# Dilated attention: whole key blocks multiplied once for two units, half-filled key blocks turned in pairs

## What was changed

With dilations 1 and 4, the half-filled blocks of two neighbouring units are written side by side into one 128-wide tile (`prob` has three tiles for two units instead of four), which is turned once. The block that both units fill is multiplied once, with 128 columns (two units) in place of two times 64. A half-filled block becomes a product of 64 rows for each head. The half products of even units use rows 64 to 127, those of odd units rows 0 to 63; the odd ones wait on a new semaphore `upper` for the even ones. In the slots in the middle of a pass with dilations 1 and 4 the order is now: `values` of step k - 1 (whole blocks, even halves), `turns` of k, `late_values` of k - 1 (odd halves), `scores` of k + 2. The two memsets of `prob` and their semaphore go; copies of the second bank have 256 columns.

```diff
--- before.py
+++ after.py
@@ -2750,11 +2750,22 @@
     def cfg(a):
         return (1, 0, 2)[a % N_CFG]
 
+    def whole_of(c, k):
+
+        return [(u, dict(units[c][u][3])[(u + 1) % 2]) for u in range(BU * k, BU * k + BU)]
+
+    def half_of(c, u):
+
+        return dict(units[c][u][3]).get(u % 2)
+
     def blocks_of(c, k):
-        return [(BU * k + i, j, v) for i in range(BU) for j, v in units[c][BU * k + i][3]]
+        return BU if c == 2 else BU + BU // 2
 
     def banks_of(c, k):
-        return -(-len(blocks_of(c, k)) // 4)
+        return -(-blocks_of(c, k) // 4)
+
+    def columns_of(c, k, j):
+        return min(blocks_of(c, k) - 4 * j, 4) * P
 
     def copier(c, k, j):
         return "act" if (j if banks_of(c, k) == 2 else k % 2) == 0 else "dve"
@@ -2784,7 +2795,7 @@
         q = late.rows[:, 0]
         o = late.o
         vals = late.rows[:, 2].rearrange("p (c l) -> p c l", l=P)
-        prob = late.rows[:, 3].rearrange("p (u n) -> p u n", n=2 * P)
+        prob = late.rows[:, 3, 0:BU * 3 * P].rearrange("p (m n) -> p m n", n=3 * P)
         pt = roll.rows[:, 2:4].rearrange("p a (b n) -> p a b n", n=TB)
         vT = pt[:, :, :, :].rearrange("p a b n -> p (a b n)")
         sneg = sb("sneg6", [P, 6, wide])
@@ -2802,7 +2813,7 @@
         T_BANK, S_BANK, O_BANK = 4, 6, 7
         consts = sem("d_consts")
         once = sem("d_once")
-        zeroed = sem("d_zeroed")
+        upper = sem("d_upper")
         bias_in = sem("d_bias_in")
         squared = sem("d_squared")
         ssq = sem("d_ssq")
@@ -3018,7 +3029,6 @@
                 join(0, 0, 1)
                 join(0, 0, 2)
                 seven.last_sums(pool, nc.gpsimd, 1, seven.s_pool)
-                nc.gpsimd.memset(prob, 0.0).then_inc(zeroed, 1)
                 for n in range(5 * PAIRS):
                     g, p = divmod(n, 5)
                     weighing, mixing = g > 0 and p == 1, g > 0 and p == 2
@@ -3040,8 +3050,6 @@
                     if mixing:
                         late.combine(nc, pool, g - 1, 6)
                         late.combine(nc, pool, g - 1, 7)
-                        pool.wait_ge(late.mixed, late.PIECES * g)
-                        nc.gpsimd.memset(prob, 0.0).then_inc(zeroed, 1)
                     join(n, 1, 1)
                     join(n, 1, 2)
                     if weighing:
@@ -3103,36 +3111,62 @@
 
                 def turns(a, k):
                     c = cfg(a)
-                    jobs = blocks_of(c, k)
-                    for j in range(banks_of(c, k)):
-                        some = jobs[4 * j:4 * j + 4]
-                        pe.wait_ge(exped, U * a + some[-1][0] + 1)
-                        if k == 0:
-                            pe.wait_ge(v_act, 2 * a + 2)
-                        need(pe, pt_act, copied_by("act", a, k))
-                        need(pe, pt_dve, copied_by("dve", a, k))
-                        for i, (u, part_, _) in enumerate(some):
-                            last = nc.tensor.transpose(bank[T_BANK + j][:, i * P:(i + 1) * P], prob[:, u % (2 * BU), part_ * P:(part_ + 1) * P], ident[:])
+                    if k == 0:
+                        pe.wait_ge(v_act, 2 * a + 2)
+                    need(pe, pt_act, copied_by("act", a, k))
+                    need(pe, pt_dve, copied_by("dve", a, k))
+                    for i in range(BU):
+                        u = BU * k + i
+                        at = (1 - u % 2) * 2 * P
+                        pe.wait_ge(exped, U * a + u + 1)
+                        last = nc.tensor.transpose(bank[T_BANK][:, i * P:(i + 1) * P], prob[:, u // 2 % BU, at:at + P], ident[:])
+                    last.then_inc(turned, 1)
+                    if banks_of(c, k) == 2:
+                        for i in range(BU // 2):
+                            u = BU * k + 2 * i
+                            n = half if half_of(c, u) is None else P
+                            last = nc.tensor.transpose(bank[T_BANK + 1][0:n, i * P:(i + 1) * P], prob[:, u // 2 % BU, P:P + n], ident[:])
                         last.then_inc(turned, 1)
 
+                def whole_values(a, k, i, n):
+                    c = cfg(a)
+                    sides = pt[:, k % 2, 0].rearrange("p (s l) -> p s l", l=half)
+                    _, v = whole_of(c, k)[i]
+                    for h in range(2):
+                        at = 2 * i + (1 - h if i % 2 else h)
+                        last = nc.tensor.matmul(bank[O_BANK][h * half:(h + 1) * half, i * half:(i + n) * half].rearrange("p (s l) -> p s l", l=half), vals[:, v, h * half:(h + 1) * half],
+                                                sides[:, at:at + (n - 1) * (3 - 2 * h) + 1:3 - 2 * h], start=(i == 0), stop=(c == 2 and i == 2))
+                    return last
+
+                def half_values(a, k, odd):
+                    rows = (slice(half, P), slice(0, half))[odd]
+                    for u in range(BU * k + odd, BU * k + BU, 2):
+                        v = half_of(cfg(a), u)
+                        if v is None:
+                            continue
+                        for h in range(2):
+                            c0 = u % BU // 2 * P + (1 - h if odd else h) * half
+                            last = nc.tensor.matmul(bank[O_BANK][h * half:(h + 1) * half, (u % BU) * half:(u % BU + 1) * half], vals[rows, v, h * half:(h + 1) * half],
+                                                    pt[rows, k % 2, 1, c0:c0 + half], start=False, stop=(odd == 1 and (u % BU == 3 or half_of(cfg(a), u + 2) is None)))
+                    return last
+
                 def values(a, k):
-                    c = cfg(a)
-                    jobs = blocks_of(c, k)
                     pe.wait_ge(pt_act, copied_by("act", a, k + 1))
                     pe.wait_ge(pt_dve, copied_by("dve", a, k + 1))
                     if k == 0:
                         pe.wait_ge(v_act, 2 * a + 2)
                         pe.wait_ge(v_dve, 2 * a + 2)
                     need(pe, out, NB * a + k)
-                    for n, (u, _, v) in enumerate(jobs):
-                        j, i = divmod(n, 4)
-                        first = n == 0 or jobs[n - 1][0] != u
-                        final = n == len(jobs) - 1 or jobs[n + 1][0] != u
-                        for h in range(2):
-                            c0 = i * P + (1 - h if u % 2 else h) * half
-                            last = nc.tensor.matmul(bank[O_BANK][h * half:(h + 1) * half, (u % BU) * half:(u % BU + 1) * half], vals[:, v, h * half:(h + 1) * half],
-                                                    pt[:, k % 2, j, c0:c0 + half], start=first, stop=final)
-                    last.then_inc(pv, 1)
+                    whole_values(a, k, 0, 2)
+                    if cfg(a) == 2:
+                        whole_values(a, k, 2, 2).then_inc(pv, 1)
+                    else:
+                        whole_values(a, k, 2, 2)
+                        half_values(a, k, 0).then_inc(upper, 1)
+
+                def late_values(a, k):
+                    pe.wait_ge(upper, NB * (a - a // N_CFG) + k + 1)
+                    half_values(a, k, 1).then_inc(pv, 1)
 
                 def turn_stats(a):
                     pe.wait_ge(exped, U * (a + 1))
@@ -3155,14 +3189,21 @@
                         turn_values(a, 2)
                         turn_values(a, 3)
                     k = slot - first_turn(a)
+                    between = cfg(a) != 2 and 0 < k < NB
+                    if between:
+                        values(a, k - 1)
                     if 0 <= k < NB:
                         turns(a, k)
+                    if between:
+                        late_values(a, k - 1)
                     if (-2 if cfg(a) == 2 else 0) <= k < NB - 2:
                         scores(a, k + 2)
                     if slot == 1 and cfg(a) == 0:
                         scores(a, 1)
-                    if 0 < k <= NB:
+                    if 0 < k <= NB and not between:
                         values(a, k - 1)
+                        if cfg(a) != 2:
+                            late_values(a, k - 1)
                     if k == NB - 1 and cfg(a) == 0:
                         turn_stats(a)
 
@@ -3270,22 +3311,22 @@
                     g, c = a // N_CFG, cfg(a)
                     u = BU * k + i
                     n = units[c][u][1]
-                    off = units[c][u][2]
+                    off = units[c][u][2] + (1 - u % 2) * P
                     w = column(c, u)
                     act.wait_ge(biased, U * a + u + 1)
                     need(act, turned, turned_by(a, max(k - 1, 0)))
                     if k == 0:
                         if a >= N_CFG:
                             act.wait_ge(late.st_stored, 16 * stat_stores(a - 1))
-                        act.wait_ge(zeroed, g + 1)
-                    nc.scalar.activation(prob[:, u % (2 * BU), off:off + n], sneg[:, (U * a + u) % 6, 0:n], ACT.Exp,
+                        need(act, late.mixed, late.PIECES * g)
```

(3 more changed lines are left out.)

## What the kernel has to compute

```python
DILATED_CONFIGS = ((128, 1), (512, 4), (2048, 16))
def dilated_window_attention(q, k, v, window, dilation, slopes):
    radius = window // (2 * dilation)      # 64 in every case
    blk = radius
    L = S // dilation
    ...
    kb = jnp.concatenate([kp[:, :-2], kp[:, 1:-1], kp[:, 2:]], axis=2)
    vb = jnp.concatenate([vp[:, :-2], vp[:, 1:-1], vp[:, 2:]], axis=2)
    scores = jnp.einsum('nbqhd,nbkhd->nbhqk', qb, kb)
    ...
    p = jnp.exp(scores - m)
    s = jnp.sum(p, axis=-1, keepdims=True)
    o = jnp.einsum('nbhqk,nbkhd->nbqhd', p / s, vb)
```

## The kernel as it stood

| | before |
|---|---|
| time, median of 3 runs | 3299.13 us (3296.92 to 3299.58) |
| profiled execution, its time | 3298.47 us |
| profiled execution, its span | 3296.7 us |
| TensorE (PE) busy | 3212.9 us, 97% |
| VectorE (DVE) busy | 1304.0 us, 40% |
| ScalarE (ACT) busy | 1105.0 us, 34% |
| GpSimd (POOL) busy | 942.5 us, 29% |
| mean granted TensorE clock | 0.994 of full speed |

### One profiled run, no edit

How to read it: one execution, slowest core, us unless ns; L and a number is a source line. 1 busy time by engine, 2 the same in 40 slices (tenths; PEclk the granted TensorE clock), 3 DMA queues, 4 the chain that set the end, 5 groups by cost and what they waited for, 6 DMA issues and landing times. The chain is left out here.

```text
span 3296.7 us, 41990 instructions
## 1 busy us (share of the span) xinstructions
PE 3212.9 (97%) x15332; PEld 1727.8 (52%) x15332; DVE 1304.0 (40%) x2832; ACT 1105.0 (34%) x2563; POOL 942.5 (29%) x710
## 2 busy tenths in 40 slices
PE   7999999999999999999999999999999999899999
PEld 3576757673545455444445545554555455454544
DVE  3525253644424334444234323432343234545522
ACT  4323232241414324233245433543454345311100
POOL 2102020216253342633311144115311521251233
PEclk9999999999999999999999999999999999999999
DMA  5201010013121122332101132114211411330321
GB/s 225 57 22 38 15 39 21 26 58 97 20 49 30 39 49 96 110 98 76 52 30 40 55 94 66 40 56 105 56 43 59 111 46 40 88 91 13 155 88 64
DMA packets 221131, 210.84 MB, mean 64 GB/s; under 512 B 63574, under 2 KB 188926, under 8 KB 215764
## 3 DMA queue, kind: packets, MB, share of 16 engines
q1 hardware_dynamic: 220736, 208.08, 21.4%
q10 hardware_dynamic: 192, 0.08, 0.0%
HBM read 157.98 MB, written 50.01 MB: 63 GB/s over the span
## 5 line engine op out<-in xcount | busy, mean ns | idle before, releaser
L2554 PE MATMUL d<-hT,roll 128*128 128x512 f32 x648 | 296.4, 600 | 2.2 <-PEq L76 2.2
L2554 PE MATMUL joint<-hT,roll 128*128 128x512 f32 x624 | 284.8, 599 | 0.0
L2591 POOL TENSOR_TENSOR w_z<-w_u,w_y 128x512 f32<-128x512 f32 x40 | 50.7, 1267 | 711.6 <-ACT w_y L2560 385.3
L670 PE MATMUL m<-hT,roll 128*128 128x512 f32 x512 | 241.0, 593 | 0.9 <-ACT pre L820 0.9
L1495 PE MATMUL n<-hT,roll 128*128 128x512 f32 x512 | 226.9, 598 | 1.8 <-PEq L76 1.8
L682 PE MATMUL m<-roll,hT 128*128 128x256 f32 x1024 | 222.0, 379 | 1.2 <-DVE v L949 1.2
L2554 PE MATMUL joint<-w_room,roll 128*128 128x512 f32 x488 | 222.4, 598 | 0.0
L2554 PE MATMUL d<-w_room,roll 128*128 128x512 f32 x472 | 215.4, 599 | 1.8 <-DVE w_x L2583 1.8
L682 PEld LDWEIGHTS m<-roll,hT 128*128 128x128 f32 x1024 | 194.4, 190 | 29.3 <-DVE v L949 1.6
L2554 PEld LDWEIGHTS d<-hT,roll 128*128 128x128 f32 x648 | 120.6, 191 | 153.2 <-issue 149.0
L3281 ACT ACTIVATE mix_f<-sneg,negmax 128x192 f32<-128x192 f32 (+1 forms) x384 | 160.9, 420 | 108.4 <-DVE negmax L3463 107.8
(11 more groups left out here) (447 smaller groups left out, 5377.0 us busy)
## 6 DMA issues: line engine op xcount, KB each, us to landing
roll<-in_w_in SPq DMA_DIRECT2D x128, 256.0 KB, 3.0
mix_f<-alpha SPq DMA_DIRECT2D x48, 192.0 KB, 6.3
xg<-in_x SPq DMA_DIRECT2D x16, 512.0 KB, 14.2
roll<-in_w_in SPq DMA_DIRECT2D x16, 512.0 KB, 4.4
rb<-r_rows SPq DMA_DIRECT2D x16, 512.0 KB, 4.8
mix_ml<-in_x SPq DMA_DIRECT2D x16, 512.0 KB, 3.6
x<-mix_ml SPq DMA_DIRECT2D x16, 512.0 KB, 2.9
o_rows<-mix_f SPq DMA_DIRECT2D x8, 1024.0 KB, 5.2
```

Of the source, the lines that this page charges most:

```text
L670: last = nc.tensor.matmul(bank[n % 2][:], w[:, k], hT[:, k, (n % 4) * TB:(n % 4 + 1) * TB], start=(k == 0), stop=(k == KC - 1))
L2554: last = nc.tensor.matmul(bank[self.bank_of(n, j, i)][:], w[:, k], x[k], start=(k == 0), stop=(k == h - 1))
L2591: nc.gpsimd.tensor_tensor(self.z[:], u, self.y[:], ALU.add).then_inc(self.pooled, 1)
```

## Measured

The kernel needs nearly the same time, 0.37% more.

| | before | after |
|---|---|---|
| time, median of 4 runs | 3299.36 us (3296.92 to 3299.98) | 3311.92 us (3310.75 to 3314.04) |
| ratio to before, 95% interval | | 1.0037 (1.0024 to 1.0049) |
| span of the profiled execution | 3296.7 us | 3312.2 us |

What follows compares the result with a forecast made beforehand. TensorE was taken to bound the stage. Gains of 10.8 us (transposes) and 5.8 us (whole blocks), gross 16.6, less 6.7 us (shape changes) and 1.6 us (waits), gave net -8.3 us: 3291 us, range 3283 to 3299.

Steps and rivals of the forecast that it cites:

- TensorE bounds this stage; every nanosecond there counts: Middle of the kernel: TensorE runs without gaps, longest wait 2.4 us in 1200 us; savings on other engines lie off the path.
- 88 transposes at 0.123 us, 10.8 us: TensorE transposes, dilations 1 and 4: 88 of 600 go, each costing 0.123 us, a gain of 10.8 us.
- Whole blocks once, 384 pairs at 0.015 us, 5.8 us: Value products of whole blocks: 768 pairs of 64 columns become 384 of 128, each saving 0.015 us, 5.8 us in all.
- Halves gain nothing by having fewer rows: Value products of half-filled blocks: 864 instructions keep their columns, so no gain is counted for fewer rows.
- I guess 0.12 us for the two added changes of shape, over 56 slots 6.7 us: Middle slots: values split into 128-row and 64-row parts with transposes between; guessed loss 0.12 us a slot, 6.7 us in all.
- 0.2 us for the wait at the end of eight passes: End of each of eight passes: odd halves wait on the even halves, 0.2 us each, a loss of 1.6 us.
- The rival way to a slower kernel: 864 half products at the scores' 0.050 us, not 0.034: 13.8 us more, giving 3304.6 us; chance of slower 0.12.

## Afterwards

### Why the prediction was wrong

The forecast was a gain of 8.3 us, 3291 us (3283 to 3299); the kernel lost 12.6 and took 3311.92 us. The main cause: the changed order makes TensorE change the shape of its array (the rows and columns that a group of products uses) five times in a slot, from one projection to the next, and not three, and each added change costs about 0.15 us in an engine that is never idle there (busy 1109.5 us of 1110). With all the new products kept and only the order of the 40 slots that also hold scores set back to three changes, the kernel took 3295.67 us, 16.3 us less than the 3311.92 of the change; and the old products with one change more in the same 40 slots took 3306.82 us, 7.8 us more than the kernel before on the same chip.

- "TensorE bounds this stage; every nanosecond there counts": right. It ran without gaps before and after, and the times of the kernels move with their slots. The removed memsets and shorter copies gave nothing that can be seen: TensorE waited for no other engine between 1690 and 2800 us, before or after.
- "88 transposes at 0.123 us, 10.8 us": too large by what a group pays at its start. The slot before holds seven transposes in 0.86 us with dilation 4 and eight in 0.97 with dilation 1, so one more costs 0.11 us. In the changed order six take 0.80, not 0.75, where they come after another shape: the second starts 0.165 us after the first, and not 0.109.
- "Whole blocks once, 384 pairs at 0.015 us, 5.8 us": the mean of 0.069 us for a pair held a share of the group's fixed start, which does not shrink with the count. The slots with dilation 16, whose order is unchanged, show it: 0.62 us for 16 instructions of 64 columns became 0.59 us for 8 of 128. That is 0.03 us for four pairs, about half of the estimate. From pair to pair the traces have 0.058 us with 64 columns and 0.109 with 128.
- "Halves gain nothing by having fewer rows": right where they stand alone (0.03 us for each instruction more), too cautious beside the scores. Between scores, where they share the 64*64 shape, twelve of them add 0.24 us, 0.020 us each.
- "I guess 0.12 us for the two added changes of shape, over 56 slots 6.7 us": this step failed. One change more cost 0.15 us with the old products (a slot of 6.16 us became 6.31) and 0.15 with the new (5.93 became 6.08), so a single one costs more than was put down for two. The two that the change added cost, with the lost company of the scores for the even halves, 0.38 us (5.93 to 6.31) with dilation 4 and 0.36 (6.07 to 6.43) with dilation 1: with the order of 40 slots put back, the kernel gained 16.3 us, where the guess has 4.8 for them. These 0.38 and 0.36 us are more than the products save: 0.23 us a slot (6.16 to 5.93) and 0.33 (6.40 to 6.07). The other 16 of the 56 slots have no scores; there the change added three changes of shape, not two (from two to five), since the odd halves form a group of their own. They lose 0.26 us (dilation 4) and 0.20 us (dilation 1).
- "0.2 us for the wait at the end of eight passes": the wait was about right, though no row stood behind it; the cost of these slots was too small. The last slot of a pass took 5.46 us and now takes 6.00 (with the projection before it and the sums of squares behind it): the values had the shape of those sums, and now a group of another shape stands between, cut by a wait. The first odd half starts 0.28 us after the last even one, 0.23 more than from pair to pair; this is the wait. The rest of the 0.54 us is, by estimate, the two added changes of shape at 0.15 us, which the sum left out in these slots.
- The rival way to a slower kernel, 64-row products at the 0.050 us of the scores, was not what happened. The time was slower for another reason.

The sum, by the slots of the two traces: the 40 slots with scores lost 5.0 us, the 16 without 3.7, the eight last ones 4.4, together 13.0. The slots with dilation 16 gave back 1.2 and the first ones of the other passes 0.1. That is 11.7 of the 12.6 us; the rest lies within the spread of the changed kernel's runs (3310.75 to 3314.04 us).

What is paid at a change of shape shows in the weight loads and in the starts. Where the projection's next group has the same shape, its first weights are loaded 0.42 us ahead, under the running product, and it starts 0.43 us after the last product; where it has another, the loader stood idle for 0.76 us and loaded as the group began, 0.52 us after the last product. Transposes that follow another shape lose a further 0.06 us between the first and the second: together 0.15. In the traces before and after, each of these distances is the same to within 0.005 us in all slots of its kind, as a fixed price would be and a wait for another engine would hardly be. The Trainium skill, TensorEngine Tiling (Array Packing), Key Properties, states: "Changing tiling mode (not just tile) drains the TensorE". This case's traces agree in so far as a change between groups costs time, 0.15 us; whether the array empties is not visible in them. The Trainium skill, TensorE: Matmul & The Clock Gate, Step-by-step, describes weight loads pulled ahead of matmuls in flight; the traces show this from the projection to the transposes (0.42 us ahead, both 128*128), and at none of the changes of shape counted here.

What stays open: the wait of 0.23 us at the end of a pass is read from the trace and was not tried by itself, and it was not tried to mend the slots without scores. Why a single transpose of 64 columns among those of 128 costs nothing, though its printed shape differs, is not shown.

### What to carry to other kernels

Where TensorE is the limit and small products are woven between large ones, count the changes of array shape between groups in the order of the work, and put groups of one shape side by side (here: transposes, whole blocks, even halves, scores, odd halves). Price a group as a fixed start and a cost for each instruction, from two slots with different counts; a mean cost hides the start, makes merging look better than it is and splitting look free.

### What was not expected of the hardware

- A change of shape between groups cost 0.15 us in two pairs of kernels that differ only in the order of their groups; it shows partly in the group before (the projection 3.63 us and not 3.54) and partly behind the first instruction of the next. A lone transpose of 64 columns among those of 128 cost nothing.
- 64-row products interleaved with scores of the same 64*64 shape cost 0.020 us an instruction, where they cost 0.03 us in a group alone.
- A 128-column value pair cost nearly as much as two of 64 columns (0.59 us for 8 instructions, 0.62 for 16).
